# First mixer: two attention scores and softmaxes before the linear values, linear gating by token tile

### What does this kernel compute?

```python
def hybrid_mixer(n, w_in, gla_gate_w2, gla_gate_b, gla_norm_g, w_out):
    B, T, _ = n.shape
    proj = n @ w_in
    gq, gk, gv, gr, glr, aq, ak, av = jnp.split(proj, IN_SPLITS, axis=-1)
    log_a = jax.nn.log_sigmoid((glr @ gla_gate_w2 + gla_gate_b).astype(jnp.float32)) / GLA_TAU
    heads = lambda t: t.reshape(B, T, GLA_HEADS, -1)
    o_gla = gla_chunked(heads(gq), heads(gk), heads(gv), heads(log_a))
    o_gla = o_gla * lax.rsqrt(jnp.mean(o_gla * o_gla, axis=-1, keepdims=True) + EPS) * gla_norm_g.astype(jnp.float32)
    o_gla = o_gla.reshape(B, T, GLA_V) * jax.nn.silu(gr.astype(jnp.float32))
    ...
    branches = [dilated_branch(q, k, v, w, d) for (w, d) in DILATIONS]
    ...
    o = jnp.concatenate([o_gla, o_att], axis=-1).astype(n.dtype)
    return o @ w_out
```

### What was edited?

On TensorE, `score(0)` and `score(1)` come before `linear_values` and the first memory transposes, and `score(2)` leads `head(0)` as before. On ScalarE the exponentials of heads 0 and 1 alternate with the squares of token tiles 0 and 1; `memory_hi(0)` follows them, then the square root. On VectorE the order is: soft 0, gating of tile 0, division 0, soft 1, gating of tile 1, inverse, `memory_lo(0)`, scaling. Instructions and their shapes are the same, except that the sum of squares of tile 0 too is now waited for (`settled`) before the next instruction.

```diff
--- before.py
+++ after.py
@@ -767,8 +767,6 @@
                             fill(i)
                 e.wait_ge(*W("mix_qk", 1))
                 linear_levels(gla, two)
-                linear_values(gla)
-                turn_memory(0)
 
                 def score(h):
                     tile, part = h // 2, (h % 2) * ATT_HD
@@ -799,9 +797,6 @@
                     last.then_inc(*M("att_value", "mix", h))
 
                 def head(h):
-                    if h == 0:
-                        score(0)
-                        score(1)
                     if h + 2 < ATT_HEADS:
                         score(h + 2)
                     for c in chunks_of_head.get(h, ()):
@@ -821,6 +816,10 @@
                     if h:
                         value(h - 1)
 
+                score(0)
+                score(1)
+                linear_values(gla)
+                turn_memory(0)
                 for h in range(4):
                     head(h)
                     if h == 0:
@@ -1271,13 +1270,19 @@
                     fill(level - 1)
                 fill(LEVELS + 1)
 
-            def linear_squares(L):
-                for t in range(TT):
-                    e.wait_ge(*W("lin_out", L.name, t))
-                    e.activation(squares[:, t, :], loose[2 + t][:, :], ACT.Square, scale=L.rms[:, t:t + 1]).then_inc(
-                        *M("lin_squares", L.name, t))
+            def linear_square(L, t):
+                e.wait_ge(*W("lin_out", L.name, t))
+                e.activation(squares[:, t, :], loose[2 + t][:, :], ACT.Square, scale=L.rms[:, t:t + 1]).then_inc(
+                    *M("lin_squares", L.name, t))
+
+            def linear_root(L):
                 e.wait_ge(*W("lin_inverse", L.name))
                 e.activation(lin_stats, lin_stats, ACT.Sqrt).then_inc(*M("lin_rms", L.name))
+
+            def linear_squares(L):
+                for t in range(TT):
+                    linear_square(L, t)
+                linear_root(L)
 
             def exponentials(r, h, source, scale):
                 top = stats[:, 8 + 4 * (h % 2):10 + 4 * (h % 2)]
@@ -1384,8 +1389,12 @@
                         if i < 20:
                             fill(i)
                 linear_exponentials(gla, two)
+                exponentials("mix", 0, probs[0], lambda t: 1.0)
+                linear_square(gla, 0)
+                exponentials("mix", 1, probs[1], lambda t: 1.0)
+                linear_square(gla, 1)
                 memory_hi(0)
-                linear_squares(gla)
+                linear_root(gla)
 
                 def attended(h):
                     if h % 2:
@@ -1395,9 +1404,7 @@
                         e.activation(mix_T.hi[:, 4 + pair, :], bank[:, 0:T], ACT.Copy).then_inc(*M("attended_hi", pair))
 
                 def head(h):
-                    if h == 0:
-                        exponentials("mix", 0, probs[0], lambda t: 1.0)
-                    if h + 1 < ATT_HEADS:
+                    if 0 < h < ATT_HEADS - 1:
                         exponentials("mix", h + 1, probs[(h + 1) % 2], lambda t: 1.0)
                     for c in chunks_of_head.get(h, ()):
                         round_ahead(base["mem_k_0"] + c)
@@ -1828,17 +1835,25 @@
                 collect(LEVELS)
                 collect(LEVELS + 1)
 
+            def linear_gate(L, t):
+                e.wait_ge(*W("lin_squares", L.name, t))
+                e.wait_ge(*W("gate_made", L.name, t))
+                e.scalar_tensor_tensor(gated_o[:, t, :], loose[2 + t][:, :], L.rms[:, t:t + 1], gate_tok[:, t, :],
+                                       ALU.mult, ALU.mult).then_inc(*M("gated_o", L.name, t))
+                settled(e.tensor_reduce(lin_stats[:, t * LIN_HEADS:(t + 1) * LIN_HEADS], by_head(squares[:, t, :]),
+                                        AX.X, ALU.add))
+
             def linear_gated(L):
                 for t in range(TT):
-                    e.wait_ge(*W("lin_squares", L.name, t))
-                    e.wait_ge(*W("gate_made", L.name, t))
-                    e.scalar_tensor_tensor(gated_o[:, t, :], loose[2 + t][:, :], L.rms[:, t:t + 1], gate_tok[:, t, :],
-                                           ALU.mult, ALU.mult).then_inc(*M("gated_o", L.name, t))
-                    last = e.tensor_reduce(lin_stats[:, t * LIN_HEADS:(t + 1) * LIN_HEADS], by_head(squares[:, t, :]),
-                                           AX.X, ALU.add)
-                settled(last)
+                    linear_gate(L, t)
+                linear_inverse(L)
+                linear_scaled(L)
+
+            def linear_inverse(L):
                 settled(e.tensor_scalar(lin_stats, lin_stats, 1.0 / LIN_DV, EPS, ALU.mult, ALU.add))
                 e.reciprocal(lin_stats, lin_stats).then_inc(*M("lin_inverse", L.name))
+
+            def linear_scaled(L):
                 e.wait_ge(*W("lin_rms", L.name))
                 for t in range(TT):
                     o = by_head(gated_o[:, t, :])
@@ -1925,9 +1940,6 @@
                             fill(i)
                 e.wait_ge(*W("mix_qk", 1))
                 linear(gla, lambda level: W("factors_cleared"), two)
-                memory_lo(0)
-                linear_gated(gla)
-
                 def soft(h):
                     e.wait_ge(*W("att_scored", "mix", h))
                     if h > 1:
@@ -1952,10 +1964,9 @@
                                                    *M("attended_lo", pair))
 
                 def head(h):
-                    if h == 0:
-                        soft(0)
-                    divide("mix", h)
-                    if h + 1 < ATT_HEADS:
+                    if h:
+                        divide("mix", h)
+                    if 0 < h < ATT_HEADS - 1:
                         soft(h + 1)
                     for c in chunks_of_head.get(h, ()):
                         rest_ahead(base["mem_k_0"] + c)
@@ -1965,6 +1976,14 @@
                     if h:
                         attended(h - 1)
 
+                soft(0)
+                linear_gate(gla, 0)
+                divide("mix", 0)
+                soft(1)
+                linear_gate(gla, 1)
+                linear_inverse(gla)
+                memory_lo(0)
+                linear_scaled(gla)
                 for h in range(4):
                     head(h)
                     if h == 0:
```

More of the change, by code:

```diff
@@ L1272, in linear_exponentials @@
                 fill(LEVELS + 1)
+            def linear_square(L, t):
[3 more added lines that the diff above has]
+            def linear_root(L):
+                e.wait_ge(*W("lin_inverse", L.name))
+                e.activation(lin_stats, lin_stats, ACT.Sqrt).then_inc(*M("lin_rms", L.name))
             def linear_squares(L):
                 for t in range(TT):
-                    e.wait_ge(*W("lin_out", L.name, t))
-                    e.activation(squares[:, t, :], loose[2 + t][:, :], ACT.Square, scale=L.rms[:, t:t + 1]).then_inc(
-                        *M("lin_squares", L.name, t))
-                e.wait_ge(*W("lin_inverse", L.name))
-                e.activation(lin_stats, lin_stats, ACT.Sqrt).then_inc(*M("lin_rms", L.name))
+                    linear_square(L, t)
+                linear_root(L)
             def exponentials(r, h, source, scale):
```

### What does the profiler show before the change?

One profiled execution on the slowest core, in us unless ns is written; L12 is line 12 of the kernel. 1 busy time (PEld: TensorE's weight loads), 2 busy tenths in 40 slices (PEclk: granted clock), 3 DMA queues, 4 the chain that ended last, 5 costly groups with the idle time before them and its releaser, 6 DMA issues.

```text
span 1900.2 us, 23597 instructions
## 1 busy us (share of the span) xinstructions
PE 1768.9 (93%) x9554; PEld 1346.4 (71%) x9554; DVE 1077.7 (57%) x1461; ACT 769.8 (41%) x1128; POOL 37.5 (2%) x32
## 2 busy tenths in 40 slices
PE   7979999999889879999989999999999989999997
PEld 6867744444334338888978788878888879878886
DVE  5655621201101027777795577777777796457775
ACT  7434511101001025444645544454445645454443
POOL 0100000000000000000020000000000020000000
PEclk9979999999999989999999999999999999999999
DMA  9513699999999995555345255545555345525540
GB/s 337 175 49 110 231 415 421 421 422 421 421 421 420 421 392 183 200 196 181 132 144 196 69 177 198 187 167 178 199 184 177 133 138 174 177 78 180 187 155 33
DMA packets 195550, 432.32 MB, mean 228 GB/s; under 512 B 9952, under 2 KB 136176, under 8 KB 170352
## 3 DMA queue, kind: packets, MB, share of 16 engines
q1 hardware_dynamic: 193248, 423.97, 60.7%
q10 hardware_dynamic: 2192, 6.82, 1.0%
HBM read 427.61 MB, written 3.15 MB: 227 GB/s over the span
## 4 chain that ended last, share of the span: by engine, by line
PE 73%; DMA 12%; DVE 10%; ACT 2%; issue 2%; DVEq 0%; ACTq 0%; SPq 0%
PE loose_banks L577 17%; PE loose_banks L581 9%; PE bank L556 8%; PE bank L558 7%; PE bank L557 7%; DMA arena<-in_expert_w 7%; PE loose_banks L930 6%; DMA lent<-in_expert_w 4%; PE loose_banks L967 3%; PE loose_banks L556 2%; PE loose_banks L558 2%; PE loose_banks L557 2%; DVE chunk_lo L1699 2%; PE loose_banks L651 1%; PE loose_banks L622 1%
## 5 line engine op out<-in xcount | busy, mean ns | idle before, releaser
L1699 DVE TENSOR_TENSOR chunk_lo<-arena,chunk_hi 128x1024 fp32r<-128x1024 f32 x416 | 512.8, 1260 | 163.3 <-ACT chunk_hi L1227 160.6
L577 PE MATMUL loose_banks<-normed_T,chunk_hi 128*128 128x512 f32 x1408 | 495.3, 396 | 4.6 <-DVE normed_T L1742 4.6
L1227 ACT ACTIVATE chunk_hi<-arena 128x1024 fp32r<-128x1024 f32 x416 | 424.4, 1051 | 120.4 <-PE bank L558 63.1
L581 PE MATMUL loose_banks<-normed_T,chunk_lo 128*128 128x256 f32 x1408 | 364.6, 279 | 0.0
L577 PEld LDWEIGHTS loose_banks<-normed_T,chunk_hi 128*128 128x128 f32 x1408 | 257.9, 188 | 55.9 <-issue 5.6
L581 PEld LDWEIGHTS loose_banks<-normed_T,chunk_lo 128*128 128x128 f32 x1408 | 265.3, 188 | 15.9
L556 PE MATMUL bank<-chunk_hi,mix_T_hi 128*128 128x512 f32 x512 | 202.3, 395 | 11.6 <-issue 7.1
L557 PE MATMUL bank<-chunk_lo,mix_T_hi 128*128 128x512 f32 x512 | 199.7, 390 | 0.0
L558 PE MATMUL bank<-chunk_hi,mix_T_lo 128*128 128x512 f32 x512 | 199.6, 390 | 0.0
L1519 ACT ACTIVATE scratch<-scratch 128x256 f32<-128x256 f32 x88 | 36.7, 418 | 322.2 <-DVE scratch L2230 322.2
L2152 DVE TENSOR_TENSOR scratch<-scratch,loose_banks 128x512 f32<-128x512 f32 x16 | 11.0, 688 | 209.7 <-issue 204.0
(11 more groups left out here) (354 smaller groups left out, 2456.0 us busy)
## 6 DMA issues: line engine op xcount, KB each, us to landing
arena<-in_expert_w SPq DMA_DIRECT2D x156, 1024.0 KB, 26.6
arena<-in_ffn_w SPq DMA_DIRECT2D x132, 1024.0 KB, 5.2
arena<-in_w_in SPq DMA_DIRECT2D x32, 1024.0 KB, 7.0
lent<-in_expert_w SPq DMA_DIRECT2D x24, 1024.0 KB, 26.0
arena<-in_xa_wkv SPq DMA_DIRECT2D x16, 1024.0 KB, 5.2
arena<-in_w_out SPq DMA_DIRECT2D x12, 1024.0 KB, 5.0
k_T<-in_expert_w SPq DMA_DIRECT2D x12, 1024.0 KB, 26.9
arena<-in_xa_wq SPq DMA_DIRECT2D x8, 1024.0 KB, 4.8
```

What stands on the lines that cost most here:

```text
L577: return e.matmul(halves, w.hi[:, k, :], src.both[:, k, :, :], start=(k == 0), stop=(k == DT - 1), skip_group_check=True)
L581: return e.matmul(halves[:, 0, :], w.lo[:, k, :], src.hi[:, k, :], start=False, stop=False, skip_group_check=True)
L1227: e.activation(chunk_part(c, chunks[c % CHUNKS].hi), chunk_source(c), ACT.Copy).then_inc(*M("chunk_hi", c))
L1699: e.tensor_tensor(lo, chunk_source(c), hi.bitcast(F32), ALU.subtract).then_inc(*M("chunk_lo", c))
```

### How fast was the old version?

| | before |
|---|---|
| time, median of 3 runs | 1902.27 us (1899.34 to 1902.79) |
| profiled execution, its own time | 1902.04 us |
| profiled execution, span | 1900.2 us |
| mean granted TensorE clock | 0.982 |
| busy: TensorE, weight load | 1768.9 us (93%), 1346.4 us (71%) |
| busy: VectorE, ScalarE | 1077.7 us (57%), 769.8 us (41%) |
| chain that ended last | PE 73%, DMA 12%, DVE 10%, ACT 2%, issue 2% |

### Did it help?

The edit hardly moved the run time (-0.21%).

The changed kernel took 1898.33 us (median of 20 runs, 1896.13 to 1900.99), the kernel before 1902.07 us (20 runs, 1899.13 to 1905.61). The medians lie 3.7 us apart. The ratio is 0.9979, 95% interval 0.9973 to 0.9986; by it the time is 4.0 us less, between 2.7 and 5.1 us. That pair lies further apart than the medians.

The account below looks back on a forecast made before the run. It took the kernel there as bound by a chain of small steps between VectorE, ScalarE and TensorE, not by DMA or TensorE. 5.0 us off the chain against 0.2 us gave 1902.3 - 4.8, about 1897.5 us; range 1893 to 1901.5.

Parts of the forecast that it names:

- The sum of 5.0 us: VectorE before the second division: first softmax and one tile's gating move into its 6.37 us idle time, 5.0 us off the chain.
- The 0.2 us for the two attention scores: TensorE before the linear values: first scores stand ahead, mostly in a wait of about a microsecond for VectorE; cost 0.2 us.
- The second memory transposes: TensorE after the memory split: they wait for its first half, now after both squares, yet end before their old time.
- The forecast's way to a loss: Second memory transposes hold up in-order TensorE, late square root precedes ScalarE's copies: some 9 us longer, 1906.5 us; slower 0.06.
- That the slow-clock stretch would only move along: TensorE at 1.2 GHz from 137 to 141 us: this slow stretch was expected to move along rather than vanish.
- The forecast's other branch: TensorE's slow stretch from 137 to 141 us: if denser work kept the clock up, up to 4 us more won.
- That the lead would reach the end whole: After the second division: the 4.8 us shift should reach expert stage and end whole, weight loads being released by chunks used.

Follow-up runs that it names:

- run 1500: Not a follow-up run: "run" is a verb here, the reordered instructions run 1500 us earlier than the place where the profiled pair's gap widens.

### Why was the prediction right, and which steps missed?

It was forecast that the time falls from 1902.3 to 1897.5 us, by 4.8 us, because VectorE's idle time is filled; it fell to 1898.33 us, by 4.0 us (ratio 0.9979, 0.9973 to 0.9986). Direction, size and mechanism held. That the size came so close is in part luck: the chain gave less than forecast, the clock then added to it, and the router took some away, as the steps below tell.

**The main cause.** Before the change VectorE, which carries the chain, stood idle while TensorE computed the linear values. The change puts the first softmax and one tile's gating into that time. From the copy of the last linear scores to the second division 20.6 us pass in the old order (in two kernels that kept the old order on VectorE and ScalarE) and 16.9 us in the new: 3.7 us less, which is what VectorE's waits in it lost (8.5 and 4.8 us). The whole kernel gained 4.0 us; that the two numbers are so close is chance, as the lead grew and shrank on the way. The old order with seven matmuls more, whose results nothing reads, in TensorE's idle time won nothing (1.0002, 0.9993 to 1.0011), though its slow-clock stretch was as short as the change's. With both tiles gated after the second softmax, the new order ran beside a slow stretch as long as that of TensorE's new order alone (16.8 us each), and the kernel still took 0.9961 (0.9948 to 0.9975) of the time before. TensorE's new order alone (the scores ahead, VectorE and ScalarE as before) gave 0.9990 (0.9981 to 0.9999), and 20.6 us over the same stretch; whether it is worth a microsecond stays open.

**The sum of 5.0 us was mis-sized in two ways.** It moved work and waits of 5.0 us into an idle time of 6.37 us, read from the trace of before. 1.6 us of that was TensorE at its lower clock level in that execution, and the 4.74 us left are less than 5.0: the values took 4.54 us there, and 2.92 us in the traces of the changed kernel and of every other variant, two of them with the old order on VectorE and ScalarE. And it priced no wait that the new order makes. In fact VectorE waits 1.73 us twice for the square of a token tile before it may gate it. The waits that went (4.74, 0.27, 1.16 and 1.0 of 2.37 us), less these two, give the 3.7 us. With both tiles gated after the second softmax instead, the same stretch took 15.0 us for 16.9, and the kernel 1895.49 us (0.9961, 0.9948 to 0.9975). So splitting the gating by token tile, one of the two parts of the change, costs 1.9 us up to the second division. How much of that reaches the end is open: in the one trace a slow-clock stretch longer by 3 us had used it up at 135 us.

**The 0.2 us for the two attention scores that now go ahead of the linear values** on TensorE were not needed: the values began 0.95 us after the start of VectorE's copy in both traces (109.67 - 108.72 and 109.40 - 108.45), as the scores fitted into TensorE's wait.

**The second memory transposes** (TensorE turns the other half of the memory) wait for the later memory split, as forecast: TensorE is idle for 5.92 us, and they still come at 121.34 for 126.53 us. The forecast's way to a loss, that this chain comes out 9 us longer and the time at 1906.5 us, did not come about; the square root with its table load ends at 120.83 us and is off the path. The Trainium skill, page "ScalarE: Activation LUTs", section "What ACT_TABLE_LOAD costs", puts a load at about 1283 ns; the trace agrees, with 1.28 us, hidden beside VectorE's work.

**That the slow-clock stretch would only move along** missed. Between 115 and 144 us it shrank from 20 to 14 us in the profiled pair, and the lead grew from 5.6 us at the second division to 8.0 us at the second head's value (142.22 and 134.19 us): 2.4 us that the clock and not the order gave. It is no fixed part of the change: with both tiles gated later the stretch was 16.8 us. The forecast's other branch, that a clock held up would win up to 4 us more, is borne out by the changed kernel with six matmuls more, whose results nothing reads, in TensorE's gap of 5.92 us: the granted clock was 1.00 for the whole stretch and the kernel took 1895.19 us (0.9956, 0.9942 to 0.9969), 3.1 us below the change by the medians.

**That the lead would reach the end whole** missed too. 8.0 us at 142 us were 8.1 us at the first routing matmul (221.75 and 213.69 us), and became 6.3 us at the router's first copy, 4.8 us at the experts (464.64 and 459.88 us) and 4.3 us by 1627 us. In the changed kernel TensorE ran 6.9 us of the window from 215 to 230 us at 1.2 GHz, where the kernel before had the upper level throughout, and lost half of it: one half in the routing matmuls, on which VectorE and ScalarE wait (8.1 to 6.3), the rest in the memory chunk whose use releases the experts' loads (6.3 to 4.8). VectorE is still 6.3 us ahead at 395 us and 4.7 us at 411 us. From there the stream of weights sets the pace, at 421 GB/s, and its lead is that of the weight load issued behind that chunk (235.19 and 230.38 us), 4.8 us.

Whether the order causes the router's slow stretch is open. It measures 6.9 us in the changed kernel and in the one with gating in one piece (0.77 over 15 us), 6.3 us beyond 215 us with the held-up clock (0.79), and 3.3 us (0.89) in the two that kept the old order on VectorE and ScalarE; in the kernel before, none. The lead that is lost against the trace of before, from the first routing matmul to 411 us, is 3.2 to 3.3 us in all three with the new order and 1.8 and 2.0 us in the two with the old, so in these traces some 1.4 us of it goes with the order. That is one execution each, and none was made that changes the router alone.

**The wider gap of the profiled pair** (5.9 us) comes from a place far from the change. At one and the same VectorE instruction the changed kernel leads by 4.3 us (1667.22 and 1662.92 us), close to the 4.0 us of all executions; at another soon after it leads by 5.9 us (1676.77 and 1670.85 us). Windows of the kernel before, and then of the changed one:

```profile
1660.00:1680.00 20.00, 17.17 (x76) 13.99 (x75) 9.23 (x18) 9.33 (x20) 0.00 (x0) 0.91 0.04 9
```

```profile
1660.00:1680.00 20.00, 17.70 (x86) 14.81 (x85) 8.49 (x12) 9.10 (x17) 0.00 (x0) 1.00 0.22 64
```

In the kernel before, the clock fell there, and in no other trace, the four variants included. How often it does is not known, as one execution was traced; the reordered instructions run 1500 us earlier. The Trainium skill, page "TensorE: Matmul & The Clock Gate", section "What's actually happening", says that the clock gate's window is free-running, so that the same kernel differs from run to run. The traces agree: kernels with the same instructions up to 110 us ran the linear values in 4.54 us once and in 2.92 us once.

### What carries over to other kernels?

Where an engine that carries a serial chain waits for another, fill the wait with the next link that is ready, and then list the new waits inside the reordered chain: here a two-line choice (gate each tile at once, or both later) was worth 1.9 us of the stretch, beside the 3.7 us of the whole move. Before a stretch of a single trace is priced, compare its durations with the same instruction at the upper clock; a wait that is partly slow TensorE may not be there to be won. Do the same before the gap of a profiled pair is explained: here 1.6 of its 5.9 us lay 1500 us behind the change. And a gain in the clock at one place says nothing yet of the end: follow the shift of one instruction through the later stages.

### What did the runs show of the hardware?

Matmuls that only hold the clock up did not always do so. Seven whose results nothing reads (6.28 us) in the old order left a slow stretch of 14 us (0.76 over 115 to 144 us, as in the change), and nothing was gained; six (5.32 us) in the new order removed it (1.00) and saved about 3 us. Why they failed in the one and not in the other is open: in the first the clock fell after TensorE had been idle for 1.73 us before 125.15 us, in the second it stayed up after 2.23 us idle before 126.84 us. And TensorE fell to its lower level in the router of the changed kernel while it was busy without a break (15.00 of 15 us), among matmuls of 72 and 36 columns, after an idle time of 0.88 us: busy time in the profile is not enough to tell that the clock will stay.
